# Gate tiles as a stream of rows in the decode steps, sigmoids in the last step, and another order at the final sums

## The diff under test

TensorE takes the gate tiles as a stream of 128 rows: eight rows at each of the three places ahead of the steps, and 20 rows in each step (4, 4, 4, 1 and 3, 4), so that the rows run out in step 5. ScalarE copies the tiles where they are complete. The first two sigmoids move from behind the loop to the beginning of the last step. At the end of the kernel VectorE adds the squares 5 and 6 ahead of the last piece, TensorE sums two parts instead of one, and one scaling stands earlier.

```diff
+class Rows:
+    def __init__(self):
+        self.done = 0
+    def take(self, n):
+        rows = range(self.done, min(self.done + n, 16 * DT))
+        self.done = rows.stop
+        return [divmod(r, DT) for r in rows]
...
-            def p_gate(m):
-                if m == 0:
-                    pe.wait_ge(q_copied, 2)
-                if m < 16:
-                    pe.wait_ge(w_in[m // 2 % 2], W_GATE + 16 * (m // 4 + 1))
-                    pe.wait_ge(in_taken, 4 + T_GATE + m)
-                    tile(7, [slot_gate(m // 2 % 2)[:, k, m % 2 * P:m % 2 * P + P] for k in range(DT)], h
-                         ).then_inc(tile_ready, 1)
+            gate_rows = Rows()
+            def p_gate(n):
+                for m, k in gate_rows.take(n):
+                    if m == k == 0:
+                        pe.wait_ge(q_copied, 2)
+                    if k == 0:
+                        pe.wait_ge(w_in[m // 2 % 2], W_GATE + 16 * (m // 4 + 1))
+                        pe.wait_ge(in_taken, 4 + T_GATE + m)
+                    last = mm(ps[:, 7, 0:TOK], slot_gate(m // 2 % 2)[:, k, m % 2 * P:m % 2 * P + P], h[k],
+                              start=(k == 0), stop=(k == DT - 1))
+                    if k == DT - 1:
+                        last.then_inc(tile_ready, 1)
...
                 s_values(b, e, 1)
+                p_gate(4)
                 if b < LAST:
                     s_maxima(b + 1)
+                p_gate(4)
                 p_second(u)
-                p_gate(u)
+                p_gate(4)
                 p_first(u + 1)
+                p_gate(1)
                 s_turn_out(b)
+                p_gate(3)
                 if b + 2 < DB:
                     s_keys(b + 2, 0)
                 p_second(u + 1)
-                p_gate(u + 1)
+                p_gate(4)
...
-            token_sums(sq[:, 0, :], y_added, y_summed)
+            pe.wait_ge(y_added, DT - 2)
+            pe.wait_ge(y_squared, DT)
+            for n in (0, 2, 1):
+                t0, cnt = TOKENS[n]
+                for part in (0, DT - 1):
+                    last = mm(ps[0:cnt, 7, n:n + 1], sq[:, part, t0:t0 + cnt], ones[:, 0:1],
+                              start=(n == 0 and part == 0), stop=(n == 1 and part > 0))
+            last.then_inc(y_summed, 1)
             turn_y(DT - 1)
...
+            def open_gates(m0, m1):
+                fn(gT[:, m0:m1, :], gT[:, m0:m1, :], ACT.Sigmoid).then_inc(gated, 1)
+
             for b in range(DB):
-                u, e = 3 + 2 * b, b % 2
+                u, e, m = 3 + 2 * b, b % 2, 3 + 5 * (b // 2) + 2 * (b % 2)
+                if b == LAST:
+                    act.wait_ge(in_taken, 4 + T_OA)
+                    open_gates(8, 12)
+                    open_gates(20, 24)
+                if e == 1:
+                    p_gate(m)
                 if b < LAST:
                     s_exp(b + 1, 1 - e)
+                if e == 0:
+                    p_gate(m)
                 p_half(u)
+                if e == 1:
+                    p_gate(m + 1)
                 if b < LAST:
                     shuffle(b + 1, 1 - e)
-                p_gate(u)
+                if e == 0:
+                    p_gate(m + 1)
                 p_half(u + 1)
-                p_gate(u + 1)
-            act.wait_ge(in_taken, 4 + T_OA)
-            def open_gates(m0, m1):
-                fn(gT[:, m0:m1, :], gT[:, m0:m1, :], ACT.Sigmoid).then_inc(gated, 1)
-
-            open_gates(8, 12)
-            open_gates(20, 24)
+                if e == 1:
+                    p_gate(m + 2)
...
+                if p == 15:
+                    square_y(6)
                 if p >= 6 and p % 4 in (2, 3):
                     copy_y(p // 4 * 2 - 2 + (p % 4 == 3))
-            square_y(6)
             square_y(7)
...
             for p in range(16):
                 d, half, q = piece(p)
+                if p == 15:
+                    add_y(5)
+                    add_y(6)
...
-                if p >= 6 and p % 4 in (2, 3):
+                if 6 <= p < 15 and p % 4 in (2, 3):
                     add_y(p // 4 * 2 - 2 + p % 2)
-            add_y(6)
-            add_y(7)
...
             dve.wait_ge(y_copied, 14)
+            v.tensor_scalar(ynat[:, 0, 0:7 * P], ynat[:, 0, 0:7 * P], yrr[:, 0:1], None, ALU.mult).then_inc(y_out[0], 1)
             dve.wait_ge(y_turned, DT)
...
             dve.sem_inc(y_scaled, 1)
-            v.tensor_scalar(ynat[:, 0, 0:7 * P], ynat[:, 0, 0:7 * P], yrr[:, 0:1], None, ALU.mult).then_inc(y_out[0], 1)
```

More of the change, by code:

```diff
@@ L853, in _ @@
             s_maxima(0)
-            p_gate(0)
+            p_gate(8)
             for u in range(1, 3):
```

## The computation

```python
def layer_forward(x, conv_prev, attend, ...):
    h = rmsnorm(x, nrm_a)
    qa, ka, va, qd, kd, vd = project(h, w_in_l)
    oa, ob = attend(qa, ka, va, qd, kd, vd)      # prompt attention; cached attention of 8 sequences
    x = x + merge(h, oa, ob, w_gate_l, w_oa, w_ob, w_o)
    f, conv_new = conv_ffn(rmsnorm(x, nrm_f), conv_prev, w_up_l, cw, cb, w_dn)
    return x + f, ...

def merge(h, oa, ob, w_gate, w_out_a, w_out_b, w_out):
    g = jax.nn.sigmoid((h @ w_gate).astype(F32)).astype(h.dtype)      # 1024 -> 2048
    ga, gb = jnp.split(g, 2, axis=-1)
    return (ga * (oa @ w_out_a) + gb * (ob @ w_out_b)) @ w_out

y = x * lax.rsqrt(jnp.mean(x * x, axis=-1, keepdims=True) + EPS) * norm_final     # both outputs
```

## Where the time went without the edit

| | before |
|---|---|
| median of 3 runs | 592.79 us (590.39 to 593.02) |
| the profiled execution's own time / its span | 591.32 us / 589.5 us |
| TensorE (PE) busy | 556.8 us, 94% |
| VectorE (DVE) busy | 420.6 us, 71% |
| ScalarE (ACT) busy | 249.9 us, 42% |
| GpSimd (POOL) busy | 63.4 us, 11% |
| moved by DMA | 142.10 MB, mean 241 GB/s |
| chain that ended last | PE 64%, SyncE's queue 14%, DVE 12%, DMA 4% |

### One profiled run, no edit

The page is one execution under the profiler, slowest core; times in us unless marked ns, Lnnn a source line. Parts: engine busy times, 40 slices in busy tenths (PEclk is TensorE's granted clock), DMA queues, the critical chain, the costliest instruction groups (busy, mean ns, idle before and its releaser), DMA issues.

```text
span 589.5 us, 11835 instructions
## 1 busy us (share of the span) xinstructions
PE 556.8 (94%) x4490; PEld 481.4 (82%) x4490; DVE 420.6 (71%) x884; ACT 249.9 (42%) x526; POOL 63.4 (11%) x160
## 2 busy tenths in 40 slices
PE   6999998899999989898999999989999999999993
PEld 4999997675765756666567899989999999999993
DVE  5774696478796876968629967987788888854432
ACT  5441422333140430404372164666777657743321
POOL 1000002612111221111100000011112111200000
PEclk9999999899999999899999999999999999999996
DMA  8799984879999999999994147045654444484402
GB/s 287 224 348 372 326 285 136 296 258 348 379 384 381 378 386 378 385 380 386 393 392 69 43 136 250 1 143 170 197 188 157 143 142 140 153 227 157 139 1 80
DMA packets 107835, 142.10 MB, mean 241 GB/s; under 512 B 13181, under 2 KB 70665, under 8 KB 107788
## 3 DMA queue, kind: packets, MB, share of 16 engines
q1 hardware_dynamic: 60124, 91.41, 44.3%
q10 hardware_dynamic: 46896, 47.71, 24.7%
q0 software_dynamic: 768, 2.36, 1.1%
HBM read 137.50 MB, written 6.32 MB: 244 GB/s over the span
## 4 chain that ended last, share of the span: by engine, by line
PE 64%; SPq 14%; DVE 12%; DMA 4%; issue 4%; ACT 2%; DVEq 0%; ACTq 0%
PE ps L654 11%; PE ps L656 11%; PE ps L655 11%; PE ps L623 7%; SPq L479 7%; SPq L470 4%; PE ps L992 4%; PE ps L994 4%; PE ps L993 4%; SPq L462 2%; DVE arena_k L1378 2%; PE ps L797 2%; PE ps L833 2%; DVE wlo L1677 2%; DMA arena_k<-in_cache_diff_k 1%
## 5 line engine op out<-in xcount | busy, mean ns | idle before, releaser
L654 PE MATMUL ps<-xhi,whi 128*128 128x288 f32 x288 | 85.3, 296 | 2.1 <-DVE wlo L1677 2.1
L655 PE MATMUL ps<-xlo,whi 128*128 128x288 f32 x288 | 85.0, 295 | 0.0
L656 PE MATMUL ps<-xhi,wlo 128*128 128x288 f32 x288 | 84.7, 294 | 0.0
L1378 DVE STREAM_TRANSPOSE arena_k<-arena_k 128x1024 f32<-128x1024 f32 x64 | 75.9, 1221 | 11.9 <-DMA arena_k<-in_cache_diff_k 11.9
L623 PE MATMUL ps<-hT,wbuf 128*128 128x288 f32 x256 | 68.8, 424 | 0.0
L623 PEld LDWEIGHTS ps<-hT,wbuf 128*128 128x128 f32 x256 | 49.2, 197 | 14.6 <-issue 1.6
L654 PEld LDWEIGHTS ps<-xhi,whi 128*128 128x128 f32 x288 | 54.0, 187 | 2.3 <-DVE wlo L1677 2.3
L654 PE MATMUL ps<-xhi,phi 128*128 128x288 f32 x184 | 54.7, 297 | 0.1
L655 PE MATMUL ps<-xlo,phi 128*128 128x288 f32 x184 | 54.3, 295 | 0.0
L656 PEld LDWEIGHTS ps<-xhi,wlo 128*128 128x128 f32 x288 | 54.2, 188 | 0.0
L656 PE MATMUL ps<-xhi,plo 128*128 128x288 f32 x184 | 54.1, 294 | 0.0
(11 more groups left out here) (268 smaller groups left out, 1243.4 us busy)
## 6 DMA issues: line engine op xcount, KB each, us to landing
arena_k<-in_cache_moba_k SPq DMA_DIRECT2D x64, 256.0 KB, 7.0
arena_k<-in_cache_diff_k SPq DMA_DIRECT2D x64, 256.0 KB, 8.4
wbuf<-in_w_up ACTq DMA_DIRECT2D x16, 1024.0 KB, 7.2
arena_v<-in_cache_moba_v SPq DMA_DIRECT2D x56, 256.0 KB, 8.5
arena_v<-in_cache_diff_v SPq DMA_DIRECT2D x56, 256.0 KB, 9.5
wbuf<-in_w_down ACTq DMA_DIRECT2D x8, 1408.0 KB, 6.2
wbuf<-in_w_in ACTq DMA_DIRECT2D x8, 1024.0 KB, 11.8
wbuf<-in_w_gate ACTq DMA_DIRECT2D x8, 1024.0 KB, 12.9
```

The costliest lines, as they stand in the source:

```text
L654: mm(ps[:, q, 0:TOK], high[:, k, :], xhi[:, k, :], start=(k == 0), stop=False)
L655: mm(ps[:, q, 0:TOK], high[:, k, :], xlo[:, k, :], start=False, stop=False)
L656: last = mm(ps[:, q, 0:TOK], low[:, k, :], xhi[:, k, :], start=False, stop=(k == DT - 1))
L1378: v.transpose(keys[:, g, :], keys[:, g, :]).then_inc(k_turned, 1)
```

## Forecast, written ahead of the run

The prediction took the decode steps to be bound by the transfers, not TensorE. Its terms were 592.8 + 0.5 - 0.8 - 0.4 + 2 = 594.1 us, rounded down to 593.5 us because part of the slow work may lie in waits; range 590 to 597.

## On the chip

The edit cost 1.0% of the run time.

| | before | after |
|---|---|---|
| median | 591.59 us (588.27 to 593.02, 4 runs) | 597.12 us (596.85 to 597.47, 4 runs) |
| profiled execution / its span | 591.32 / 589.5 us | 596.87 / 595.0 us |
| PE busy | 556.8 us | 561.2 us |
| moved by DMA | 142.10 MB | 142.10 MB |

The ratio is 1.0102, with a 95% interval of 1.0054 to 1.0149: the change makes the kernel slower, by 5.5 us in the medians. (The median before was 592.79 us in the three runs that the forecast started from; a fourth run made it 591.59 us.)

A forecast was written before the change was run, and what follows sets the result against it.

The forecast's parts named there:

- doubt about TensorE's clock: Steps 5 to 7: gaps without gate tiles drop TensorE to 1.2 GHz, doubling 3.57 us value products; 2 us lost.
- The queues' backlog should hide this, and I allow 0.5 us: Early steps: some 2 us more TensorE work each hides behind the transfers that bound them; 0.5 us lost.
- The gate tile of step 6: Before step 6's turned results: removing the 3.88 us tile gains only 0.8 us, as value products also need ScalarE's shuffle.
- No gain from the sigmoids: After the loop: sigmoids leave ScalarE's list, but TensorE then VectorE carry the chain there; counted as nothing.
- the 0.4 us foreseen: Kernel end: two adds move ahead, one of 0.47 us goes, 1.11 us sums double their products; about 0.4 us gained.

## Afterwards

### Why the prediction was wrong

The forecast was 593.5 us, 590 to 597, from 592.8 us before: a loss of 0.7 us, most of it from a doubt about TensorE's clock. The change took the kernel from 591.59 to 597.12 us. The main cause is that gate rows (a gate tile is eight of them) were taken from steps 5 and 6, where they kept TensorE's clock up, and put into steps 0 to 4, where it had no room. With the gate tiles put back alone, the kernel took 589.0 us, 8.1 us less than with the whole change. The two halves were priced apart: with extra products in steps 5 and 6, whose results nobody reads, it took 592.89 us; with 16 instead of 20 rows in each of the steps 0 to 5 and the last eight in step 6, 590.69 us.

- **"The queues' backlog should hide this, and I allow 0.5 us" is the step that failed.** The early steps, with two and a half gate tiles instead of two, were said to be bound by the transfers still, because the queues' share was above 1. TensorE had no such room: in the kernel before it was busy for all 25 us between 157 and 182 us. With 20 rows the steps 0 to 3 each took 24.9 to 25.4 us, where the kernel before had taken 22.8 us for the first two and 24.4 to 24.5 us for the next two: 5.8 us more together. The slack in the transfers hid a part, but not all: step 4 took 23.99 instead of 26.56 us. From step 1's keys to step 7's it was 148.37 instead of 145.17 us. VectorE's wait for landing keys fell from 11.9 to 1.1 us, and it now waited 11.8 us for the maxima that TensorE turns for the softmax. The share of the queues told nothing of this; it was 1.05 after and 1.06 before in that stretch. With 16 rows a step the wait for keys was 14.1 us and the stretch 146.46 us, and the kernel took 2.2 us less than with 20 and the extra products.
- **The clock was named, but its term was too small.** The forecast counted 2 us, from 3.6 us at each of two places at somewhat over half a chance each. These figures by themselves make about 4 us, and with that the sum is about 596 us instead of 594.1. The fall did come, with other prices: in the changed kernel the last keys' products (step 7's) took 3.32 instead of 1.95 us, the turned results of step 6 1.97 instead of 0.85 us and the value products of step 7 4.81 instead of 3.57 us, each 1.1 to 1.4 us longer and not 3.6. From the start of the last keys' products to the end of those value products it was 22.25 instead of 18.45 us, 3.8 us more. With eight extra products at each of three places in steps 5 and 6, this stretch was 18.46 us again and the kernel took 592.89 us, 4.2 us less; a part of that may be a second fall of the clock behind the steps, which the trace with the extra products lacks (1.56 us there). The lowest and the highest clock granted in the windows were 0.50 and 1.00. The Trainium skill, "TensorE: Matmul & The Clock Gate", section "What's actually happening", lists the same two states, 1.2 and 2.4 GHz, and says that activity releases the throttle. The run with the extra products agrees: with 23.80 instead of 18.30 us of work from 256 to 280 us the clock was 1.00 instead of 0.85.
- **The gate tile of step 6 gave nothing back, not 0.8 us.** The tile's 3.88 us stood on the path, and the forecast took back only 0.8 of them, as the products behind it also need ScalarE's shuffle. It missed that VectorE's scaling of step 6's results is nearer: it ended at 290.93 us, the tile at 291.27 us. So the tile's removal could give back 0.34 us at most: it was almost wholly in the shadow of that wait. Without it TensorE stood idle for 3.60 us and went on at 1.2 GHz; with eight extra products in its place the turned results took 0.85 us again.
- **No gain from the sigmoids: nothing speaks against it.** The first two moved from 300.1 us, behind the loop's last copy, to 296.8 us, but TensorE and VectorE carried the chain there, as foreseen. No run tried them alone.
- **The end gained more than the 0.4 us foreseen, in the traces.** From the last piece's add to the end it was 10.24 instead of 11.59 us. All three of VectorE's adds left the path, where the forecast took away one with the others moved: the sums start 0.61 instead of 1.95 us behind that add. Doubling their products cost 0.23 us (1.34 instead of 1.11 us), not as much again. With the gate tiles put back this end stays (10.27 us), and the kernel is at 0.9977 of the one before (0.9953 to 1.0002), so the gain is not clear of the noise of the runs.

### What to carry to other kernels

Work that can stand anywhere is worth most in the stretch where an engine would otherwise wait on the critical path: before taking it out of there, look whether it runs in the shadow of another engine's chain, and what the engine's clock does without it. Count an engine's busy time per step against the step's real bound before adding to each step; filling waits gains nothing while the transfers set the pace, and here half a tile more a step made TensorE the bound. Look at a third engine's waits to see which of the two it is: here VectorE's waits for landing keys all but went (11.9 to 1.1 us) and new ones for TensorE's maxima came (11.8 us), while its waits for the products with the keys hardly changed. The queues' share did not tell, as it was 1.05 to 1.06 either way.

### What the runs showed of the hardware

TensorE's clock fell although it was not idle throughout: from 267 to 271 us of the changed kernel its products were broken by waits of 0.97 and 1.71 us, the granted clock was 0.58 in the second half of that stretch, and the keys' products behind it ran at 0.50. More work can make a kernel faster for this reason: 24 extra products made this one 4.2 us shorter. And a gap with the same busy time does not always have the same result: 1.90 us of work in 4 us, at about 390 us, was followed by a full clock in the kernel with 16 rows a step and by 0.62 in the changed kernel. The stretch from the steps to the last piece's add took 282.39 to 282.44 us in the three traces in which the clock fell there, and 280.82 to 280.97 us in the four in which it did not.
